# First feed-forward stage: where the next weight tile is split, and how the mixing norm is summed

**Profiler page.** The page is one execution under the profiler, slowest core; times in us unless marked ns, Lnnn a source line. Parts: engine busy times, 40 slices in busy tenths (PEclk is TensorE's granted clock), DMA queues, the critical chain, the costliest instruction groups (busy, mean ns, idle before and its releaser), DMA issues.

```text
span 1209.2 us, 19694 instructions; the slowest of 8 cores (1174.5 to 1209.2 us)
## 1 busy us (share of the span) xinstructions
PE 1148.3 (95%) x7972; PEld 1048.3 (87%) x7972; DVE 819.4 (68%) x1217; ACT 462.9 (38%) x852; POOL 455.1 (38%) x315
## 2 busy tenths in 40 slices
PE   8989999999999799999999998999985789999998
PEld 6989999999998799999999996777864569999998
DVE  5877777777779777777777769657875993222203
ACT  4544444444453444444444447032242442100002
POOL 2655555555512355555545527021224550000000
PEclk8999999999999899999999999999998899888889
DMA  8232333233322233222222321234545626777784
GB/s 258 86 97 101 105 105 105 105 105 105 119 76 86 70 105 105 104 97 94 94 102 105 123 88 54 72 107 149 195 123 137 164 83 199 221 233 241 225 229 140
DMA packets 46450, 154.60 MB, mean 128 GB/s; under 512 B 5652, under 2 KB 8796, under 8 KB 45764
## 3 DMA queue, kind: packets, MB, share of 16 engines
q1 hardware_dynamic: 46104, 153.24, 39.8%
q10 hardware_dynamic: 256, 0.10, 0.0%
HBM read 148.08 MB, written 6.35 MB: 128 GB/s over the span
## 4 chain that ended last, share of the span: by engine, by line
PE 71%; DVE 17%; issue 4%; ACT 3%; DMA 2%; POOL 2%; SPq 0%; DVEq 0%; ACTq 0%; POOLq 0%
PE psum L546 52%; PE psum L740 15%; DVE head_root L1607 3%; DVE probs L1678 2%; DVE gate_lo L481 1%; PE psum L887 1%; DVE h_lo L1309 1%; DVE other_lo L481 1%; DVE probs L1660 1%; DMA gate_raw<-ffn_units 1%; ACT probs L1200 1%; DVE k_t L1609 1%; PE psum L712 1%; DVE row_sum L1672 1%; DMA x<-x_t 1%
## 5 line engine op out<-in xcount | busy, mean ns | idle before, releaser
L546 PE MATMUL psum<-h_hi,other_hi 128*128 128x256 f32 x608 | 174.9, 288 | 11.3 <-DVE other_lo L493 6.2
L546 PE MATMUL psum<-h_hi,gate_hi 128*128 128x256 f32 x608 | 173.9, 286 | 5.1 <-DVE b_lo L1340 2.6
L546 PE MATMUL psum<-h_lo,other_hi 128*128 128x256 f32 x608 | 173.6, 286 | 0.0
L546 PE MATMUL psum<-h_hi,other_lo 128*128 128x256 f32 x608 | 173.6, 285 | 0.0
L546 PE MATMUL psum<-h_lo,gate_hi 128*128 128x256 f32 x608 | 173.1, 285 | 0.0
L546 PE MATMUL psum<-h_hi,gate_lo 128*128 128x256 f32 x608 | 173.0, 285 | 0.0
L1416 DVE SCALAR_TENSOR_TENSOR x<-psum,x 128x512 f32<-128x512 f32 x176 | 117.7, 681 | 22.0 <-PE psum L546 21.9
L546 PEld LDWEIGHTS psum<-h_hi,other_hi 128*128 128x128 f32 x608 | 118.1, 194 | 14.2 <-DVE other_lo L493 6.4
L546 PE MATMUL psum<-hid_hi,w_hi 128*128 128x512 f32 x320 | 125.1, 391 | 0.0
L546 PE MATMUL psum<-hid_lo,w_hi 128*128 128x512 f32 x320 | 124.7, 390 | 0.0
L546 PE MATMUL psum<-hid_hi,w_lo 128*128 128x512 f32 x320 | 124.5, 389 | 0.0
(11 more groups left out here) (270 smaller groups left out, 2413.6 us busy)
## 6 DMA issues: line engine op xcount, KB each, us to landing
plain<-plain_units SPq DMA_DIRECT2D x69, 512.0 KB, 4.7
gate_raw<-ffn_units SPq DMA_DIRECT2D x44, 512.0 KB, 4.6
other_raw<-ffn_units SPq DMA_DIRECT2D x44, 512.0 KB, 4.5
w_raw<-ffn_units SPq DMA_DIRECT2D x44, 512.0 KB, 3.3
w_raw<-plain_units SPq DMA_DIRECT2D x31, 512.0 KB, 4.5
raw<-plain_units SPq DMA_DIRECT2D x10, 512.0 KB, 5.1
x<-x_t SPq DMA_DIRECT2D x16, 256.0 KB, 10.6
w_raw<-split_units SPq DMA_DIRECT2D x7, 512.0 KB, 4.2
```

The costliest lines, as they stand in the source:

```text
L546: mm = pe.matmul(out, w, m, start=first and n == 0, stop=last and n == 2, skip_group_check=onto)
```

**Timings so far.**

| | before |
|---|---|
| median of 3 runs | 1210.17 us (1207.6 to 1225.73) |
| profiled execution, its own time | 1210.98 us |
| its span on the slowest core (core 6) | 1209.2 us |
| PE busy | 1148.3 us, 95% |
| DVE busy | 819.4 us, 68% |
| ACT busy | 462.9 us, 38% |
| POOL busy | 455.1 us, 38% |
| chain that ended last | PE 71%, DVE 17%, issue 4%, ACT 3%, DMA 2%, POOL 2% |

**Reference program.**

```python
def rms_norm(x, g):
    y = x * lax.rsqrt(jnp.mean(x * x, axis=-1, keepdims=True) + EPS)
    return y * g

def swiglu_ffn(x, g, w_in, w_out):          # D_FF = 2816
    gate, up = jnp.split(rms_norm(x, g) @ w_in, 2, axis=-1)
    return (jax.nn.silu(gate) * up) @ w_out

def trunk_layer(x, pe, mixer, ffn1, mix_g, merge_w, ffn2, ple):
    x = x + 0.5 * swiglu_ffn(x, *ffn1)
    h = rms_norm(x, mix_g)
    o_a, o_b, state = mixer(h)              # projections of h to q, k, v, then attention
    ...
```

**Patch.** In the second pass, slot 1 of the first group (`plain_hi`, `plain_lo`) is split at the end of the first pass: on ACT ahead of the last output tile's split, and on POOL instead of DVE. The squares and their sum for the first 512 tokens, final after the first pass, are made in the periods of the second pass by the routine that already made the second half's sum in the first pass (`half_square`, `half_sum`), and their column sum and root (`token_stats(0)`, `token_roots(0)`) come before the pass ends. After the second pass only the second chunk's eight pieces are squared and added. The order of the normed pieces now puts the first chunk of six tiles first, nine instead of four pieces are finished by DVE between the last additions to `x`, and the first value products wait for pieces of their own chunk alone. The root no longer has a buffer of its own.

```diff
 TILE_ORDER = [0, 1, 2, 5, 6, 7, 3, 4]
-NORM_ORDER = [(m, c) for m in TILE_ORDER for c in range(NCH)]
-NORM_TILE = {m: NCH * (TILE_ORDER.index(m) + 1) for m in range(KD)}
+NORM_ORDER = [(0, 0), (1, 0), (2, 0), (5, 0), (6, 0), (7, 0), (0, 1), (1, 1), (2, 1), (3, 0), (4, 0), (5, 1), (6, 1), (7, 1), (3, 1), (4, 1)]
+NORM_DONE = {tile: n + 1 for n, tile in enumerate(NORM_ORDER)}
 N_NORM = len(NORM_ORDER)
-
-SPLIT_AFTER = [0, 5, 8, 11]
+SECOND = [m for m, c in NORM_ORDER if c == 1]
+
+SPLIT_AFTER = [4, 8, 8, 13]
+SPLIT_LO_AFTER = {10: 2, 14: 3}
+LO_AT = {2: 0, 3: 1, 4: 2, 5: 3, 6: 4, 9: 5, 11: 6, 12: 7, 13: 8}
...
         square, nxt = tensor("square", [P, 3, CW], square_at)
-        root, _ = tensor("root", [P, TOK], nxt)
-        sumsq, _ = tensor("sumsq", [P, TOK], o_at + 4 * 4 * TOK)
+        sumsq, _ = tensor("sumsq", [P, CW], o_at + 4 * 4 * TOK)
         k_t, _ = tensor("k_t", [P, PAIRS, TOK], hid_at)
...
                         half_stats(number + 1, sum_b, sum_b_done, KD)
+                    else:
+                        token_stats(0, sum_b, sum_b_done, 2 * KD)
                     last, ev = group + FF_GROUPS - 1, e + E_LAST
...
                     cols = slice(512 * row, 512 * (row + 1))
-                    pe.wait_ge(h_lo_done, NORM_TILE[k])
+                    pe.wait_ge(h_lo_done, NORM_DONE[k, V_FIRST[part][0] * P // CW])
                     pe.wait_ge(split_lo_done, u + 1)
...
                             mm.then_inc(psum_full, 1)
-            def token_stats():
+            def token_stats(c, sums, sums_done, count):
                 pe.wait_ge(half_root_done, 4)
-                for c, (c0, n) in enumerate(CH):
-
-                    pe.wait_ge(sumsq_done, N_NORM - NCH + c + 1)
-                    pe.matmul(psum[:, 6 + c, 0:n], ones[:], sumsq[:, c0:c0 + n], start=True, stop=True).then_inc(stat_full, 1)
+                pe.wait_ge(sums_done, count)
+                pe.matmul(psum[:, 6 + c, 0:CW], ones[:], sums[:], start=True, stop=True).then_inc(stat_full, 1)
             def token_columns():
...
             values(0)
-            token_stats()
+            token_stats(1, sumsq, sumsq_done, len(SECOND))
             values(1)
...
                                scale=gain[:, gain_at:gain_at + 1]).then_inc(h_hi_done, 1)
-                if n >= 3:
-                    act.wait_ge(sumsq_done, n - 2)
-                act.activation(square[:, n % 3, 0:w], x[:, m, c0:c0 + w], ACT.Square).then_inc(square_done, 1)
-
-            def roots():
-                for c, (c0, n) in enumerate(CH):
-                    act.wait_ge(stat_full, c + 1)
-                    act.activation(root[:, c0:c0 + n], psum[:, 6 + c, 0:n], ACT.Sqrt, bias=eps[:],
-                                   scale=1.0 / D_MODEL).then_inc(root_done, 1)
+                if c == 0:
+                    return
+                s = SECOND.index(m)
+                if s == 0:
+                    act.wait_ge(hid2_lo_done, 4 * FF_GROUPS * 2)
+                if s >= 3:
+                    act.wait_ge(sumsq_done, s - 2)
+                act.activation(square[:, s % 3, 0:w], x[:, m, c0:c0 + w], ACT.Square).then_inc(square_done, 1)
+
+            def token_roots(c):
+                c0, n = CH[c]
+                act.wait_ge(stat_full, c + 1)
+                act.activation(rstd[:, c0:c0 + n], psum[:, 6 + c, 0:n], ACT.Sqrt, bias=eps[:],
+                               scale=1.0 / D_MODEL).then_inc(root_done, 1)
             def half_roots(number):
...
             def half_square(number, m):
-                act.wait_ge(x_in[1][m], 16)
-                if m >= 4:
-                    act.wait_ge(sum_b_done, m - 3)
-                act.activation(sq_b[m % 4], x[:, m, HALF:TOK], ACT.Square).then_inc(sq_b_done, 1)
+                n, c0 = KD * number + m, 0 if number else HALF
+                if number == 0:
+                    act.wait_ge(x_in[1][m], 16)
+                if n >= 4:
+                    act.wait_ge(sum_b_done, n - 3)
+                act.activation(sq_b[m % 4], x[:, m, c0:c0 + HALF], ACT.Square).then_inc(sq_b_done, 1)
             def ffn1():
...
                     group = FF_GROUPS * number
-                    if t:
-                        plain_hi(act, group, 1)
                     plain_sigmoid(group, e)
...
                         difference_hi(number, operand)
-                    first_period(number, group + PLAIN, e + E_HEAD, () if t else (0, 1))
+                    first_period(number, group + PLAIN, e + E_HEAD, (0, 1))
                     for i in range(1, LOOP):
-                        period(number, group + PLAIN + i, e + E_HEAD + E_PERIOD * i, (i + 1,) if t == 0 and i + 1 < KD else ())
+                        period(number, group + PLAIN + i, e + E_HEAD + E_PERIOD * i, (i + 1,) if i + 1 < KD else ())
                     last, el = group + FF_GROUPS - 1, e + E_LAST
...
                     if t == 0:
+                        plain_hi(act, last + 1, 1)
                         out_hi(act, last, number, 1, 1)
...
                 e_out = E_FFN - E_OUT
-                act.wait_ge(hid2_lo_done, 4 * FF_GROUPS * 2)
+                token_roots(0)
                 for n in range(N_NORM):
...
                     norm_hi(n, e_out - E_OUT if c == 0 else e_out + m + 1)
-                    if n == 0:
+                    for u, at in enumerate(SPLIT_AFTER):
+                        if n == at:
+                            split_hi(U_VALUES + u)
+                    if n == 4:
                         out_hi(act, last, number, 1, 1)
-                    if n in SPLIT_AFTER:
-                        split_hi(U_VALUES + SPLIT_AFTER.index(n))
             def split_hi(u):
...
             ffn1()
-            roots()
+            token_roots(1)
             projections()
...
                 dve.wait_ge(root_done, c + 1)
-                dve.reciprocal(rstd[:, c0:c0 + n], root[:, c0:c0 + n]).then_inc(rstd_done, 1)
+                dve.reciprocal(rstd[:, c0:c0 + n], rstd[:, c0:c0 + n]).then_inc(rstd_done, 1)
             def half_inverse(number, parts=(0, 1)):
...
                     group = FF_GROUPS * number
-                    if t:
-                        plain_lo(dve, group, 1)
                     plain_gates(group, e)
...
                     difference_lo(number, T1)
+                    dve.wait_ge(pair_lo_done, 4 * (2 * (group + 1)))
                     combine(dve, strassen_pair((2 * (group + PLAIN)), number), (group + PLAIN), 0)
...
                     if n == 7:
+                        split_lo(U_VALUES)
+                    if n == 8:
                         out_lo(dve, last, 1, 1)
-                    if n in (6, 10, 13, 14):
-                        norm_lo(done)
+                    if n in LO_AT:
+                        norm_lo(LO_AT[n])
                         done += 1
-                    if n == 13:
-                        split_lo(U_VALUES)
+                split_lo(U_VALUES + 1)
                 for n in range(done, N_NORM):
                     norm_lo(n)
-                    if n in SPLIT_AFTER[1:]:
-                        split_lo(U_VALUES + SPLIT_AFTER.index(n))
+                    if n in SPLIT_LO_AFTER:
+                        split_lo(U_VALUES + SPLIT_LO_AFTER[n])
             def split_lo(u):
...
             def norm_sums():
-                for n, (m, c) in enumerate(NORM_ORDER):
-                    c0, w = CH[c]
+                for n in range(len(SECOND)):
                     pool.wait_ge(square_done, n + 1)
-                    step = TILE_ORDER.index(m)
-                    if step == 0:
-                        pool.tensor_copy(sumsq[:, c0:c0 + w], square[:, n % 3, 0:w]).then_inc(sumsq_done, 1)
+                    if n == 0:
+                        pool.tensor_copy(sumsq[:], square[:, 0, :]).then_inc(sumsq_done, 1)
                     else:
-                        pool.wait_ge(sumsq_done, n - NCH + 1)
-                        pool.tensor_tensor(sumsq[:, c0:c0 + w], sumsq[:, c0:c0 + w], square[:, n % 3, 0:w],
-                                           ALU.add).then_inc(sumsq_done, 1)
+                        pool.wait_ge(sumsq_done, n)
+                        pool.tensor_tensor(sumsq[:], sumsq[:], square[:, n % 3, :], ALU.add).then_inc(sumsq_done, 1)
             def half_sum(number, m):
-                pool.wait_ge(sq_b_done, m + 1)
+                n = KD * number + m
+                pool.wait_ge(sq_b_done, n + 1)
                 if m == 0:
+                    if number:
+                        pool.wait_ge(half_stat_full, 4)
                     pool.tensor_copy(sum_b[:], sq_b[0]).then_inc(sum_b_done, 1)
                 else:
-                    pool.wait_ge(sum_b_done, m)
+                    pool.wait_ge(sum_b_done, n)
                     pool.tensor_tensor(sum_b[:], sum_b[:], sq_b[m % 4], ALU.add).then_inc(sum_b_done, 1)
...
                     for i in range(LOOP):
```

(10 more changed lines are left out.)

**Effect.** The kernel now needs 1.2% less time.

| | before | after |
|---|---|---|
| median of 6 runs each | 1210.08 us | 1196.68 us |
| ratio, 95% interval | | 0.9878 (0.984 to 0.9917) |
| profiled execution, its own time | 1210.98 us | 1196.39 us |
| its span on the slowest core | 1209.2 us (core 6) | 1194.5 us (core 2) |

The kernel is 1.2% faster, clear of the noise and by less than 2%. The medians are of all runs (1207.6 to 1225.73 us before, 1194.07 to 1267.4 us after), while every ratio here leaves out the executions in which the cores of a die were slowed, as in that of 1267.4 us.

The account below looks back on a forecast made before the run. TensorE was taken to set the pace, so only its waits could be won: 6.2 + 2.9 + 5.4 = 14.5 us, less 1.5 us, makes 13 us and 1197 us, with 1190 to 1207 us in 8 of 10 cases.

Parts of the forecast that it names:

- The wait between the passes: Between the passes TensorE waits 6.18 us for DVE's remainder of the slot 1 tile; made earlier on another engine, 6.2 us won.
- The clock behind the wait: After the 6.18 us gap TensorE's granted clock is 0.87 over 22 us; most of 2.9 us was expected back.
- The value stage: At the value projection TensorE waits 1.15, 1.68 and 2.58 us for split weights and normed pieces; nearly all 5.4 us go.
- fewer adds on POOL: Value projection: halving POOL's adds, beside which a normed piece takes DVE 1.64 us instead of 0.68; part of 5.4 us.
- five more early pieces: Value projection: DVE gets five more normed pieces before the last addition to x; part of 5.4 us, not sized apart.
- waits by chunk: Value projection: the first products wait for their own chunk only; part of 5.4 us, not sized apart.
- The deduction: 1.5 us off: POOL may slow operand steps at the first pass's end, and seven-product groups need their remainders earlier.
- the way to the other side: Second pass: eight squares and adds delay POOL's work for TensorE, about 3 us each, 24 us lost, 1221 us; over 2% slower 0.02.

**Why the prediction was right, and which steps were off.**

The time forecast, 1197 us, was met: 1196.68 us against 1210.08 us before, a ratio of 0.9878 (0.984 to 0.9917). The main cause is that TensorE no longer stands still at two places, because DVE's work for the next stage is done earlier. On the median core the stage at the start of the second pass became 8.3 us shorter and the value stage 8.8 us, and the second pass took 5.0 us back.

**The wait between the passes (forecast 6.2 us): right.** TensorE had waited 6.18 us for the remainder of the second weight tile (slot 1) of the second pass's first group; with its split moved to the end of the first pass the stage is 6.3 us shorter (17.85 to 11.51 us). With this part of the change alone, on a chip where the kernel before took 1231.32 us, the kernel was faster by a ratio of 0.9908 (0.9874 to 0.9943), and the wait was gone; with the split alone put back it returned at 6.2 us.

**The clock behind the wait (forecast 2.9 us): right in kind, 2.0 us in size.** The 96 plain products behind it take 11.52 us where they took 13.48 on the median core. The forecast took 0.13 of 22 us on core 6; there it was 2.5 us (14.02 to 11.52). The Trainium skill, TensorE: Matmul & The Clock Gate, section "What's actually happening", says that the array's clock is gated to half when TensorE idles and returns with activity. The traces agree: 0.87 over the 22 us behind the wait before, 1.00 over 30 us without it.

**The value stage (forecast 5.4 us): right that its waits go, too small, and partly for the wrong reason.** The waits of 1.15, 1.68 and 2.58 us went, and with them 7.9 us: 1.3 behind the output projections and 6.6 in the first 96 value products; 0.9 us more is half of the column sum, of which 0.5 us came back in the second pass, where it is made now. A wait costs more than itself there. When only four pieces were made between the last additions to x instead of nine, a wait of 3.0 us came back and the 96 products took 4.9 us more on the median core. On one of the cores the clock was 0.65, a mean of its two levels of 1.2 and 2.4 GHz, over the 4.86 us behind the wait; on another it stayed at 1.00 and the products took only 3.3 us more.

The forecast named three reasons: fewer adds on POOL, five more early pieces, waits by chunk. The runs price them apart:

- The early pieces count most, 4.9 us. With four of them instead of nine the 96 products took 26.6 us instead of 21.8.
- Fewer adds are worth 1.6 us, and not by faster pieces: those beside POOL's adds took 1.72 us each, against 1.64 before. With all sixteen adds put back behind the second pass TensorE waited only 0.9 us for DVE, the 96 products took 23.0 us against 28.8 with the old order, four early pieces and sixteen adds, and 0.4 us was lost in front of them.
- The waits by chunk alone carry nothing: with waits for both chunks the stage stayed at 21.76 us.

What counts is that DVE begins its pieces while TensorE is still at the output projections, in gaps that had been 0.67 us long between two additions. The 1.3 us in front of the value products stayed won with four early pieces. The trace puts them down to the remainder of the first value weight tile, which DVE had finished at 739.57 us, just before TensorE's first value product at 739.66 us, and which it now makes at 722.81 us; this was not tried apart, and neither was the new order of the pieces, which may hold part of what lies between the 28.4 us of before and the 26.6 us with four early pieces.

That POOL slows these pieces at all was read rightly from the trace. The Trainium skill, SBUF — State Buffer, section "Who interferes with whom", says that a DVE instruction with two inputs in SBUF contends with a GpSimd instruction that reads SBUF, and one with at most one such input, outside the 2-port modes, does not. The trace agrees: pieces of `h_lo`, which read x and `h_hi`, take 1.64 to 1.72 us beside the adds and 0.68 us without, while the additions to x, which read PSUM and x, take 0.6 to 0.7 us in both.

**The deduction (forecast 1.5 us): too small, and in the wrong place.** The forecast feared that POOL would slow the operands made at the end of the first pass, and that the groups multiplied by the seven-product scheme would need their remainders too early. The operands lost nothing: 11.51 us for the 96 products that use them first, the same on every core at full clock with the early split. The cost came from the squares and their sums in the second pass, which the forecast had only as the way to the other side, at 3 us a square: the nine middle groups (periods) took 285.99 us instead of 280.95, 0.5 of it the moved column sum. Left out alone, with all else kept, the nine took 281.6 us at full clock instead of 285.0; with the split alone they did not move (281.1). So the squares cost 3.5 to 4.5 us, about half a microsecond each in the mean, though 1.2 to 1.9 us were lost in the first period alone. What the trace shows beside it is DVE slowed by POOL's adds: the remainders of the gate tiles take 1195 ns in the mean instead of 1078, the longest 2317 ns instead of 1217, and TensorE waits 3.0 us for DVE instead of 0.7; with the squares left out the longest took 1224 ns. The squares themselves, on ACT, and the adds, on POOL, were only left out together, so ACT's share stays open.

So the sum came out partly by luck, by errors that cancel: 12.0 us of stages (8.3 + 8.8 - 5.0, rounded) stand against the forecast's 14.5 - 1.5 = 13; the value stage was under-rated by 2.5 us (3.4 with the column sum), the clock over-rated by 0.9 and the cost under-rated by 3.5. The remaining 1.4 us of the 13.4 us between the medians lie within the interval (10.0 to 19.4 us).

**What to carry to other kernels.**

Where an engine is the last link of a handover between two stages, look for gaps in its list before the handover and put there whatever is already computable: here five more pieces in gaps of 0.67 us removed a wait of 3.0 us and made the stage 4.9 us shorter, and halving the adds that slow them is worth 1.6 us. A wait on TensorE is to be priced with the clock behind it: 3.0 us of wait cost 4.9 us on the median core, and 3.3 us on the one core whose clock did not fall. Work moved into a stage where TensorE is fully busy is not free even when the engines that do it are more than half idle over the kernel: eight squares and adds cost 3.5 to 4.5 us there and won 1.6 us, and the kernel with the new order and the early split but all sums at the end measured a ratio of 0.9854 (0.9789 to 0.9919), which the intervals do not tell from the 0.9878 of the whole change.

**What the runs showed of the hardware.**

The same kernel, the one before, took 1210.08 us in the first comparison, and 1231.32 and 1185.65 us on the two chips of the experiments. On the first of these two, cores of one execution had different clocks in the same stretch of the second pass, with TensorE busy all the time. Busy time from 450 to 570 us with the split alone, core 0, then core 7:

```profile
450.00:570.00 120.00, 120.00 (x845) 113.07 (x844) 88.78 (x123) 52.97 (x92) 66.73 (x48) 1.00 0.28 99
```

```profile
450.00:570.00 120.00, 120.00 (x782) 111.57 (x781) 86.90 (x117) 50.26 (x86) 62.13 (x45) 0.93 0.31 102
```

A gain of a few microseconds on TensorE's waits is therefore best read per stage on cores at full clock. On the others the small waits for DVE shrink: with the squares in the second pass and the split put back, TensorE waited 2.2 and 2.6 us for DVE's products in the nine periods on cores 0 and 1, and at most 0.7 us on the other six, where DVE's additions to x took the same 0.68 us.

A wait does not always bring the clock down. Behind the same wait of 3.0 us, in the kernel with four early pieces, the granted clock fell on seven cores (26.4 to 26.7 us for the 96 products) and stayed at 1.00 on one (25.0 us). In the kernel before, it was 0.95 from 737 to 770 us on cores 0, 1, 2 and 7, whose 96 products took 28.9 us, and 1.00 on the other four, with 27.8 us for the same products and waits.
